# A hybrid decoder step: all products of cached keys and queries on GpSimd, every second low part of the projection's weights on VectorE

## The chip, the cores and the metric

The kernel runs on one core of a Trainium2 chip. Times are device microseconds of one execution; lower is better.

## The reference, cut to what matters

One layer of a decoder for a prompt of 2048 tokens and for 8 sample tokens, each sample with 4096 cached rows. RMSNorm, then one input projection whose columns feed a gated convolution, a forgetting attention of 8 heads and a memory attention of 4 heads; then group norms, an output projection, and a SwiGLU feed-forward. For the samples, the scores of the new query against the cached keys are what the change touches:

```python
p = h @ w_in                                     # (2048 x 1024) @ (1024 x 2568)
...
k_past = cache_k[l, page_table].reshape(B, n_past, FOX_HEADS, HEAD_DIM)
s = jnp.einsum('bqhd,bkhd->bhqk', q, k_all) * scale
s = jnp.einsum('bqhd,bmhd->bhqm', q_m, mem_k) * (HEAD_DIM ** -0.5)
```

All data is float32. The kernel keeps the precision by splitting each matrix into a high part and a low part (the rest) and making three products of them.

## The kernel before

`project_all` is the kernel's first stage, about 537 us long. The weights' columns are cut into six blocks of 428 (`W`). The tokens go in two halves of eight tiles (of 128). A step `n` is one quarter of the contraction (an item of weights, two 128-row pieces of a column block, 856 columns in all) for four token tiles: 24 matmuls. Steps 0 to 47 are the first half, with the sample's own products in every second group of four steps; steps 48 to 95 are the second half; steps 96 to 103 project the memory tokens. A column block lasts eight steps, and its four items are first used in four successive steps. The second half's first column block (steps 48 to 55) is still there from the first half. During steps 44 to 51 the second half's tokens are normalised and turned (transposed on TensorE), during 92 and 93 the memory tokens.

All engines walk the same list of steps, each in its own order and without a common clock:

- SyncE loads item i into one of three raw buffers, six steps ahead of its use, once the low part of item i - 3 is made (L397). It also loads the cached keys: 66 entries (64 groups of four pages, 1 MB each, and two of memory keys) into four buffers, entry g at step 15 + 1.12 g, once entry g - 4 is done (L405). Every entry takes four DMAs.
- ScalarE copies an item to its high part (L576), four steps ahead of its use, and after the evacuation of the group before. It evacuates the products (L603) and stores them.
- The low part, raw minus high, is made by VectorE for items 0 and 4 to 7 (L697) and by GpSimd for all others (L517).
- An entry's product with the query (L528 on GpSimd, L723 on VectorE) is followed by VectorE's reduction over the 64 columns of a head (L730), which frees the buffer (`keys_done`). VectorE walks the reductions at step 15 + 1.12 g + 2.3, GpSimd its products at 15 + 1.12 g + 1. After every eight page entries VectorE adds the scores to a tile (L735).
- GpSimd makes the reciprocal root of each token tile's sum of squares (L508, L510), VectorE applies it (L689), TensorE turns the tile (L841), ScalarE and VectorE split it (L587, L709).
- TensorE waits for the low part of a step's item (L869), which comes after its high part, and for the evacuation of each bank (L875).

Before the change an entry's product is made by GpSimd unless g % 3 is 2, and then by VectorE just ahead of the reduction: 44 on GpSimd, 22 on VectorE.

Of the kernel before, what the change touches and what calls it, by code (L numbers as in the profile page):

```python
# [18 lines left out]
ALU = mybir.AluOpType  # L19
# [16 lines left out]
DB = 8  # L36
# [128 lines left out]
def project_all(nc, c, io, scratch, dec, shared, common, key_pages, last_page, first_head, y_first):  # L165
# [12 lines left out]
    RAWS, SPLIT, XS, OUTS, KEYS = 3, 5, 5, 4, 4  # L178
# [5 lines left out]
    N_ITEMS = 4 * len(LOADED) + MEM_ITEMS  # L184
# [8 lines left out]
    ENTRIES = [("page", g) for g in range(MEM_AT)] + [("mem", m) for m in range(2)] + [("page", g) for g in range(MEM_AT, KEY_GROUPS)]  # L193
# [89 lines left out]
    def key_time(g):  # L283
        return KEYS_FROM + KEYS_PACE * g

    def by_pool(g):
        return g % 3 != 2

    pool_keys = [g for g in range(len(ENTRIES)) if by_pool(g)]
    dve_keys = [g for g in range(len(ENTRIES)) if not by_pool(g)]  # L290
    dve_items = [0, 4, 5, 6, 7]
    pool_items = [item for item in range(N_ITEMS) if item not in dve_items]

    with ExitStack() as ctx:
# [3 lines left out]
        at = RAWS * 2 * W  # L298
# [29 lines left out]
        mem = dec.mem_scores[:].rearrange("p (b t h) -> p b t h", b=DB, t=2)  # L328
# [11 lines left out]
        def shape(slot, item):  # L340
# [2 lines left out]

        names = ("x0 x1 x2 x3 x4 squared var rstd normed h_turned h_hi h_lo gains bias w0 w1 w2 w_hi w_lo_dve w_lo_pool step made evac "
                 "st0 st1 st2 st3 zeroed zero_out ready s_made s_row s_fold s_out s_stored s_kept "
                 "q0 q1 keys0 keys1 keys2 keys3 pool_done prod_done keys_done "
                 "g_turned g_z g_low g_abs g_exp g_ln g_logf g_scan g_tok_made g_off g_offset g_cum g_tok_out g_stored logf_stored gs_x gs_low gs_abs gs_exp gs_ln gs_logf gs_out "
                 "const_filled const_shaped const_done tables same masked scanned offsets cum_made cum_turned row_major qm_in seq seq_max own_in link maxed peak_turned peak_wide all_max shifted head_in")
        with stage(nc, names) as (block, s):
# [13 lines left out]
            def key_product(g):  # L363

                kind, at = ENTRIES[g]
                part = page_k[g % KEYS]
                if kind == "mem":
                    return (part.rearrange("p b (t c) -> p b t c", t=2),
                            q_mem[at][:, 0:4, :].unsqueeze(2).to_broadcast([P, 4, 2, MW]))
                return part, q_row[:, at // 8 % 2, :].unsqueeze(1).to_broadcast([P, 4, FW])  # L370
# [133 lines left out]
            @block.gpsimd  # L504
            def _(pool):
                def rstd_of(u):
                    pool.wait_ge(s.squared, u + 1)
                    pool.tensor_scalar(rstd[:, u:u + 1], ss[:, u:u + 1], 1.0 / D, EPS, ALU.mult, ALU.add).then_inc(s.var, 1)  # L508
                    pool.wait_ge(s.var, u + 1)
                    pool.tensor_tensor(rstd[:, u:u + 1], rstd[:, u:u + 1], c.minus_half[:], ALU.pow).then_inc(s.rstd, 1)  # L510

                def split_lo(item):
                    w = item_width(item)
                    pool.wait_ge(s.w_hi, item + 1)
                    if item >= SPLIT:
                        pool.wait_ge(*released(item - SPLIT))
                    pool.tensor_tensor(lo[:, item % SPLIT, 0:2 * w], raw[:, item % RAWS, 0:2 * w], hi[:, item % SPLIT, 0:2 * w].bitcast(F32),  # L517
                                       ALU.subtract).then_inc(s.w_lo_pool, 1)

                def multiply(g):  # L520
                    kind, at = ENTRIES[g]
                    if kind == "mem":
                        pool.wait_ge(s.qm_in, 16 * DB)
                    else:
                        pool.wait_ge(q_in[at // 8 % 2], 16 * (at // 16 + 1))
                    pool.wait_ge(keys_in[g % KEYS], 64 * (g // KEYS + 1))
                    part, query = key_product(g)
                    pool.tensor_tensor(part, part, query, ALU.mult).then_inc(s.pool_done, 1)  # L528

                fill_constants(pool, c, soft, s)  # L530
                pool.memset(ss[:, SAMPLE:SAMPLE + 1], 1.0).then_inc(s.ready, 1)
                pool.memset(hs[:].bitcast(F32), 0.0).then_inc(s.ready, 1)
                pool.memset(zero, 0.0).then_inc(s.zeroed, 1)
                pool.wait_ge(s.const_shaped, 3)
                pool.tensor_tensor(fold[0:2 * DB, :], c.ident[0:2 * DB, 0:DB], c.ident[0:2 * DB, DB:2 * DB], ALU.add).then_inc(s.ready, 1)
                pool.memset(ones[:], 1.0).then_inc(s.ready, 1)
                table = io.cache_logf.rearrange("l n r h -> (l n) (r h)")
                done = 0
                for n in steps():
                    for u in units_at(square_step, n):  # L540
                        rstd_of(u)
                    if n == -1:
                        pool.wait_ge(s.tables, 48)
                        for g in range(2):
                            pool.indirect_dma_start(page_logf[:, g].rearrange("p r h -> p (r h)"), None, table,
                                                    bass.IndirectOffsetOnAxis(ap=c.page_index[:, g:g + 1], axis=0)).then_inc(c.gathered, 16)
                    if n == 4:
                        pool.wait_ge(s.same, 1)
                        pool.affine_select(out=before[:], in_=head_of[:].unsqueeze(1).to_broadcast([P, NT, FH]), compare_op=ALU.is_gt, fill=0.0, base=0,
                                           pattern=[[FH, NT], [0, FH]], channel_multiplier=-1).then_inc(s.masked, 1)  # L550
                    for item in items_at(n, SPLIT_BEFORE):
                        if item in pool_items:
                            split_lo(item)
                    while done < len(pool_keys) and int(key_time(pool_keys[done])) + 1 <= n:
                        multiply(pool_keys[done])
                        done += 1
                for g in pool_keys[done:]:
                    multiply(g)

            @block.scalar  # L560
            def _(act):
# [122 lines left out]
            def _(dve):  # L684
# [26 lines left out]

                def keys(g):
                    kind, at = ENTRIES[g]
                    if by_pool(g):
                        dve.wait_ge(s.pool_done, pool_keys.index(g) + 1)
                    else:
                        if kind == "mem":
                            dve.wait_ge(s.qm_in, 16 * DB)
                        else:
                            dve.wait_ge(q_in[at // 8 % 2], 16 * (at // 16 + 1))  # L720
                        dve.wait_ge(keys_in[g % KEYS], 64 * (g // KEYS + 1))
                        part, query = key_product(g)
                        dve.tensor_tensor(part, part, query, ALU.mult).then_inc(s.prod_done, 1)  # L723
                        dve.wait_ge(s.prod_done, dve_keys.index(g) + 1)
                    b = at // 8
                    if kind == "page" and at % 8 == 0 and b:

# [23 lines left out]
                done = 0  # L751
# [2658 lines left out]
```

## Time and profile before

| | |
|---|---|
| median of 3 runs | 2715.67 us (2711.28 to 2717.49) |
| profiled execution | 2715.3 us, span 2713.6 us |
| TensorE busy | 2603.3 us (96%) |
| VectorE busy | 1786.7 us (66%) |
| GpSimd busy | 1721.6 us (63%) |
| ScalarE busy | 1253.7 us (46%) |
| DMA | 497 MB, mean 183 GB/s |

Engines in the profile: PE is TensorE's matmul, PEld its weight load, DVE is VectorE, ACT is ScalarE, POOL is GpSimd, SPq is SyncE's queue of DMA issues. Busy shares are over the whole span; the projection is its first fifth. DRAM buffers are named by tensor (`in_w_in`), SBUF ones by tile: `common` holds the raw weights in this stage, `stock` three of the four key buffers and the token tiles, `key_pages` the fourth key buffer.

### The profile page before, as it was taken

To read this page: it belongs to the slowest core of one execution; us is meant where nothing else is said; L and a number is where in the kernel's file an instruction comes from. 1 tells how busy PE (TensorE), PEld (TensorE's weight loads), DVE (VectorE), ACT (ScalarE), POOL (GpSimd) and SP (SyncE) were. 2 spreads that over 40 slices of the span, in tenths; PEclk is the share of its full clock that TensorE was granted. 3 is DMA by queue.
4 is the path that set the end of the run, shared out by engine and by line. 5 is a ranking of instruction groups with operands and counts; after the bars stand their busy time and mean duration, and the time that the engine had idled before them with its cause. 6 is when DMAs were issued, how large, how long until landed. Compare 5 with 4: busy or idle time off the path is not lost. (4 is left out here: it accounts for less than half of the span.)

```text
span 2713.6 us, 42362 instructions
## 1 busy us (share of the span) xinstructions
PE 2603.3 (96%) x14706; PEld 2356.3 (87%) x14706; DVE 1786.7 (66%) x2315; ACT 1253.7 (46%) x2238; POOL 1721.6 (63%) x1004
## 2 busy tenths in 40 slices
PE   8999999989999998899989999999999999999998
PEld 7999898877787777787789998999999997888887
DVE  5365688488888888642376767676776674454564
ACT  4222321377777777744454444444534432222343
POOL 3386687489999999665656766677756660222232
PEclk9999999999999999999999999999999999999999
DMA  6587898666667667785636343534345546755564
GB/s 207 177 256 252 271 294 293 174 183 183 177 177 195 179 181 186 231 263 188 201 105 175 115 133 113 176 115 133 115 125 149 154 109 205 238 174 180 182 227 139
DMA packets 471718, 497.17 MB, mean 183 GB/s; under 512 B 173179, under 2 KB 360566, under 8 KB 470474
## 3 DMA queue, kind: packets, MB, share of 16 engines
q1 hardware_dynamic: 450722, 468.96, 57.6%
q10 hardware_dynamic: 20496, 24.45, 2.6%
q8 instruction: 118, 1.93, 0.3%
q0 software_dynamic: 288, 1.05, 0.1%
q14 instruction: 94, 0.77, 0.1%
HBM read 397.06 MB, written 94.16 MB: 181 GB/s over the span
## 5 line engine op out<-in xcount | busy, mean ns | idle before, releaser
L2877 PE MATMUL ps_gate_up<-h_hi,w_hi 128*128 128x344 f32 (+1 forms) x1584 | 509.7, 322 | 15.8 <-DVE h_lo L2736 12.0
L2878 PE MATMUL ps_gate_up<-h_lo,w_hi 128*128 128x344 f32 (+1 forms) x1584 | 507.2, 320 | 0.0
L2879 PE MATMUL ps_gate_up<-h_hi,w_lo 128*128 128x344 f32 (+1 forms) x1584 | 504.7, 319 | 0.0
L2877 PEld LDWEIGHTS ps_gate_up<-h_hi,w_hi 128*128 128x128 f32 x1584 | 298.7, 189 | 20.1 <-DVE h_lo L2736 12.9
L2879 PEld LDWEIGHTS ps_gate_up<-h_hi,w_lo 128*128 128x128 f32 x1584 | 300.6, 190 | 0.0
L2878 PEld LDWEIGHTS ps_gate_up<-h_lo,w_hi 128*128 128x128 f32 x1584 | 299.2, 189 | 0.0
L881 PE MATMUL ps_proj<-w_hi,h_lo 128*128 128x428 f32 (+1 forms) x800 | 283.6, 355 | 0.0
L2721 DVE TENSOR_TENSOR w_lo<-stock,w_hi 128x2048 fp32r<-128x2048 f32 x64 | 154.7, 2417 | 162.0 <-ACT w_hi L2612 162.0
L1601 DVE TENSOR_TENSOR split_halves<-ps_turned,split_halves 128x512 fp32r<-128x512 f32 (+1 forms) x352 | 210.6, 614 | 66.2 <-ACT split_halves L1485 63.9
L3071 POOL TENSOR_TENSOR stock<-common 128x512 f32<-128x512 f32 x55 | 83.2, 1521 | 268.2 <-DMA common<-in_w_down 267.9
L3273 PE MATMUL ps_down<-wd_hi,split_halves 128*128 128x512 f32 x616 | 241.1, 391 | 6.5 <-DVE wd_lo L3181 6.5
L3274 PE MATMUL ps_down<-wd_lo,split_halves 128*128 128x512 f32 x616 | 240.2, 390 | 0.0
L3275 PE MATMUL ps_down<-wd_hi,act_lo 128*128 128x512 f32 x616 | 240.2, 390 | 0.0
L1485 ACT ACTIVATE split_halves<-ps_turned 128x512 fp32r<-128x512 f32 (+1 forms) x352 | 185.9, 539 | 111.3 <-PE ps_turned L1424 97.2
L2564 POOL TENSOR_TENSOR stock<-common 128x512 f32<-128x512 f32 x64 | 104.2, 1628 | 188.6 <-DVE w_lo L2721 188.6
L3119 ACT ACTIVATE split_halves<-stock 128x768 fp32r<-128x768 f32 (+2 forms) x114 | 83.1, 774 | 294.7 <-PE ps_down L3275 288.7
L1424 PE MATMUL ps_turned<-ident,probs 128*128 128x128 f32 x1216 | 196.4, 279 | 15.7 <-DVE split_halves L1601 9.9
L1424 PEld LDWEIGHTS ps_turned<-ident,probs 128*128 128x128 f32 x1216 | 145.9, 142 | 59.5 <-DVE split_halves L1601 23.1
L3197 DVE TENSOR_TENSOR acc<-acc,ps_down 128x512 f32<-128x512 f32 x96 | 62.3, 684 | 201.4 <-PE ps_down L3275 201.4
L528 POOL TENSOR_TENSOR stock<-stock,q_row 128x2048 f32<-128x2048 f32 x32 | 158.1, 4948 | 31.7 <-DMA stock<-in_cache_k 31.7
L730 DVE TENSOR_REDUCE part_scores<-stock 128x32 f32<-128x2048 f32 x48 | 109.5, 2285 | 96.0 <-POOL stock L528 95.4
L1333 POOL TENSOR_TENSOR common<-common,lead 128x2048 f32<-128x2048 f32 x43 | 156.2, 3633 | 18.3 <-DMA common<-in_cache_v 18.3
(408 smaller groups left out, 7228.5 us busy)
## 6 DMA issues: line engine op xcount, KB each, us to landing
stock<-in_cache_k SPq DMA_DIRECT2D x192, 256.0 KB, 3.4
common<-in_cache_v SPq DMA_DIRECT2D x172, 256.0 KB, 3.0
stock<-act_combined SPq DMA_DIRECT2D x56, 704.0 KB, 4.3
common<-in_w_gate SPq DMA_DIRECT2D x33, 1024.0 KB, 5.4
common<-in_w_up SPq DMA_DIRECT2D x33, 1024.0 KB, 5.9
common<-in_w_down SPq DMA_DIRECT2D x44, 512.0 KB, 5.9
page_v<-in_cache_v SPq DMA_DIRECT2D x84, 256.0 KB, 3.0
common<-in_w_in SPq DMA_DIRECT2D x44, 428.0 KB, 4.7
```

The source lines that it names most:

```text
L528: pool.tensor_tensor(part, part, query, ALU.mult).then_inc(s.pool_done, 1)
L881: mm = pe.matmul(ps[:, bank, 0:w], a_lo, w_hi[:, d, :], start=False, stop=(j == 3 and d == 1))
L1333: pool.tensor_tensor(part.rearrange("p a (h d) -> p a h d", d=HD), part.rearrange("p a (h d) -> p a h d", d=HD), weights.unsqueeze(3).to_b ...
L1424: turned = pe.transpose(out[:, r * P:(r + 1) * P], probs(u.head, QCH * u.ch + r, u.j * P, (u.j + 1) * P), c.ident[:])
L1485: act.activation(a.p_hi[:, m % PARTS, r0 * P:], ps_t[:, bank_of["unit", m], r0 * P:], ACT.Copy).then_inc(s.t_hi, 1)
L1601: dve.tensor_tensor(a.p_lo[:, m % PARTS, r0 * P:], ps_t[:, bank_of["unit", m], r0 * P:], a.p_hi[:, m % PARTS, r0 * P:].bitcast(F32), ALU.s ...
L2877: pe.matmul(acc, a_hi, h_hi[:, d, :], start=d == 0 and name not in ADDS, stop=False, skip_group_check=name in ADDS)
L2878: pe.matmul(acc, a_hi, h_lo[:, d, :], start=False, stop=False, skip_group_check=name in ADDS)
L2879: mm = pe.matmul(acc, a_lo, h_hi[:, d, :], start=False, stop=d == H - 1, skip_group_check=name in ADDS)
L3273: pe.matmul(out, a_hi[:, n % 2, j, :], w_hi[:, slot, :], start=first, stop=False)
L3274: pe.matmul(out, a_hi[:, n % 2, j, :], w_lo[:, slot, :], start=False, stop=False)
L3275: mm = pe.matmul(out, a_lo[:, n % 2, j, :], w_hi[:, slot, :], start=False, stop=end)
```

## The change

All 66 products go to GpSimd, and VectorE keeps the reductions. Of the low parts, those of items 9, 11, ... 51 go from GpSimd to VectorE (18 of 856 columns and 4 of 512), so that VectorE has 27 and GpSimd 25. Buffers, loads and the list of steps stay as they are. One semaphore, `multiplied`, takes the place of two.

```diff
-    def by_pool(g):
-        return g % 3 != 2
-
-    pool_keys = [g for g in range(len(ENTRIES)) if by_pool(g)]
-    dve_keys = [g for g in range(len(ENTRIES)) if not by_pool(g)]
-    dve_items = [0, 4, 5, 6, 7]
+    dve_items = [0, 4, 5, 6, 7] + list(range(9, N_ITEMS, 2))
     pool_items = [item for item in range(N_ITEMS) if item not in dve_items]
@@ gpsimd, multiply(g)
-                    pool.tensor_tensor(part, part, query, ALU.mult).then_inc(s.pool_done, 1)
+                    pool.tensor_tensor(part, part, query, ALU.mult).then_inc(s.multiplied, 1)
@@ gpsimd, at the end of each step
-                    while done < len(pool_keys) and int(key_time(pool_keys[done])) + 1 <= n:
-                        multiply(pool_keys[done])
+                    while done < len(ENTRIES) and int(key_time(done)) + 1 <= n:
+                        multiply(done)
                         done += 1
-                for g in pool_keys[done:]:
-                    multiply(g)
@@ vector, keys(g)
-                    if by_pool(g):
-                        dve.wait_ge(s.pool_done, pool_keys.index(g) + 1)
-                    else:
-                        if kind == "mem":
-                            dve.wait_ge(s.qm_in, 16 * DB)
-                        else:
-                            dve.wait_ge(q_in[at // 8 % 2], 16 * (at // 16 + 1))
-                        dve.wait_ge(keys_in[g % KEYS], 64 * (g // KEYS + 1))
-                        part, query = key_product(g)
-                        dve.tensor_tensor(part, part, query, ALU.mult).then_inc(s.prod_done, 1)
-                        dve.wait_ge(s.prod_done, dve_keys.index(g) + 1)
+                    dve.wait_ge(s.multiplied, g + 1)
```

## Rows read from the trace of the kernel before

**Rows 1.** The page's busy time, share of the span and instructions of each engine.

```profile
PE 2603.3 (96%) x14706; PEld 2356.3 (87%) x14706; DVE 1786.7 (66%) x2315; ACT 1253.7 (46%) x2238; POOL 1721.6 (63%) x1004
```

**Rows 2.** Stretches: length, busy us (instructions) per engine, clock, DMA share, GB/s.

```profile
169.35:210.84 41.49, 41.49 (x212) 39.08 (x211) 24.66 (x13) 8.73 (x14) 31.62 (x9) 1.00 0.82 263
108.80:497.70 388.90, 378.92 (x1950) 359.18 (x1950) 258.70 (x132) 91.64 (x169) 298.06 (x87) 1.00 0.85 275
345.00:382.50 37.50, 37.50 (x196) 36.16 (x196) 30.17 (x15) 7.92 (x16) 31.42 (x10) 1.00 0.93 301
382.50:424.00 41.50, 40.95 (x211) 39.23 (x210) 39.02 (x13) 11.11 (x18) 40.04 (x14) 1.00 0.93 293
424.00:465.00 41.00, 35.84 (x177) 34.19 (x176) 32.17 (x20) 6.12 (x11) 31.10 (x9) 0.96 0.85 276
```

**Rows 3.** Waits, 424 to 450 us: total us, times, longest.

```profile
ACT w_hi L576 <- DMA common<-in_w_in: 17.1, 3, 9.8
...
PEld ps_proj L879 <- POOL w_lo L517: 5.5, 1, 5.5
```

**Rows 4.** Timeline of SyncE's queue, 395 to 445 us: start, us, issues.

```profile
395.61 0.39 SPq L400 DMA_DIRECT2D common<-in_w_in  x1
...
421.00 0.43 SPq L400 DMA_DIRECT2D common<-in_w_in  x1
429.66 3.60 SPq L423 DMA_DIRECT2D stock<-in_cache_k  x4
```

**Rows 5.** Timeline of VectorE, from all over the projection: start, us, instruction.

```profile
51.46 1.04 DVE L697 TENSOR_TENSOR w_lo<-common,w_hi 128x856 fp32r<-128x856 f32 x1
...
292.82 1.28 DVE L689 SCALAR_TENSOR_TENSOR stock<-stock,rstd,gain 128x1024 f32<-128x1024 f32 x1
...
299.73 2.62 DVE L689 SCALAR_TENSOR_TENSOR stock<-stock,rstd,gain 128x1024 f32<-128x1024 f32 x1
...
415.09 4.88 DVE L735 SCALAR_TENSOR_TENSOR lead<-part_scores,lead 128x256 f32<-128x256 f32 x1
...
420.58 6.03 DVE L723 TENSOR_TENSOR stock<-stock,q_row 128x2048 f32<-128x2048 f32 x1
...
505.64 0.67 DVE L709 TENSOR_TENSOR h_lo<-ps_turned,split_halves 128x512 fp32r<-128x512 f32 x1
```

**Rows 6.** Groups of VectorE, 108.8 to 504.5 us: busy us, mean ns, idle before.

```profile
L730 DVE TENSOR_REDUCE part_scores<-stock 128x32 f32<-128x2048 f32 x48 | 109.5, 2285 | 96.0 <-POOL stock L528 95.4
L723 DVE TENSOR_TENSOR stock<-stock,q_row 128x2048 f32<-128x2048 f32 x16 | 53.1, 3317 | 0.0
```

**Rows 7.** Timeline of ScalarE, 380 to 401 us.

```profile
382.50 0.53 ACT L603 ACTIVATE proj_out<-ps_proj 128x428 f32<-128x428 f32 x1 [0.64 <-PE ps_proj L881]
...
384.65 0.92 ACT L576 ACTIVATE w_hi<-common 128x856 fp32r<-128x856 f32 x1 [1.62 <-issue]
...
400.19 0.92 ACT L576 ACTIVATE w_hi<-common 128x856 fp32r<-128x856 f32 x1 [4.04 <-DMA common<-in_w_in]
```

**Rows 8.** Timeline of GpSimd, 180 to 316 us.

```profile
181.36 4.64 POOL L528 TENSOR_TENSOR stock<-stock,q_row 128x2048 f32<-128x2048 f32 x1
185.97 2.03 POOL L517 TENSOR_TENSOR w_lo<-common,w_hi 128x856 fp32r<-128x856 f32 x1
...
312.04 2.65 POOL L517 TENSOR_TENSOR w_lo<-common,w_hi 128x856 fp32r<-128x856 f32 x1 [5.21 <-ACT w_hi L576]
```

**Rows 9.** Groups of GpSimd, 108.8 to 504.5 us: busy us, mean ns, idle before.

```profile
L528 POOL TENSOR_TENSOR stock<-stock,q_row 128x2048 f32<-128x2048 f32 x32 | 158.1, 4948 | 31.7 <-DMA stock<-in_cache_k 31.7
L517 POOL TENSOR_TENSOR w_lo<-common,w_hi 128x856 fp32r<-128x856 f32 x33 | 78.2, 2378 | 25.9 <-ACT w_hi L576 25.9
L528 POOL TENSOR_TENSOR key_pages<-key_pages,q_row 128x2048 f32<-128x2048 f32 x11 | 53.8, 4895 | 22.2 <-DMA key_pages<-in_cache_k 21.9 <-issue 0.3
```

**Rows 10.** Timeline of TensorE at 302 us.

```profile
302.40 0.66 PE L841 MATMUL ps_turned<-ident,stock 128*128 128x128 f32 x4 [2.49 <-DVE stock L689]
```

**Rows 11.** Timeline of TensorE at 508 us.

```profile
508.78 0.60 PE L841 MATMUL ps_turned<-ident,stock 128*128 128x128 f32 x4
```

More of the change, by code:

```diff
@@ L345, in project_all @@
                  "st0 st1 st2 st3 zeroed zero_out ready s_made s_row s_fold s_out s_stored s_kept "
-                 "q0 q1 keys0 keys1 keys2 keys3 pool_done prod_done keys_done "
+                 "q0 q1 keys0 keys1 keys2 keys3 multiplied keys_done "
                  "g_turned g_z g_low g_abs g_exp g_ln g_logf g_scan g_tok_made g_off g_offset g_cum g_tok_out g_stored logf_stored gs_x gs_low gs_abs gs_exp gs_ln gs_logf gs_out "
```

## The prediction

> **What bounds the kernel now.** I read the page first: TensorE is busy for 96% of the span [rows 1], so the time moves only where TensorE waits, and the change touches the projection alone (0 to about 537 us). Next the stretches of the projection's second half, in blocks of eight steps: 345 to 382.5 us is one block, 37.5 us of TensorE without a gap, or 4.69 us a step. The next two contain the losses: TensorE is idle for 0.55 us in 382.5 to 424, and for 5.2 us in 424 to 465, where the granted clock also falls to 0.96 (another 1.6 us) [rows 2]. Together some 7.3 us: that is what the change can win back there.
>
> Then the waits of 424 to 450 us, to see who was late. TensorE waits 5.5 us in one piece, for a low part by GpSimd, but ScalarE's high parts, which come ahead of the low ones, had waited 17.1 us for weights from DRAM [rows 3]. So the loads were late. SyncE's queue says why: after the weight load at 421.00 it issues nothing until 429.66 [rows 4], because the next key load waits for `keys_done`, and VectorE was stuck: an addition of scores took 4.88 us and a product 6.03 us [rows 5]. The same kind of product takes 3.32 us on average beside GpSimd [rows 6], and the shortest are 2.28 us. VectorE waits for a whole GpSimd instruction to end: 6.03 is 3.75 plus 2.28. `tensor_reduce` is untouched by it (2285 ns on average in 48) [rows 6].
>
> The bound is thus a loop: GpSimd or VectorE late, keys done late, SyncE late, weights late, high parts and evacuations late, TensorE idle. GpSimd is busy for 298 of the 388.9 us in which products run [rows 2].
>
> **How late may GpSimd be?** Call S the start of the step at which a block's first new high part is due, four steps before its use. For the block after 382.5: the last tile is evacuated at 382.50, the high part runs 384.65 to 385.57 [rows 7], a low part on GpSimd takes 2.03 [rows 8], so 387.6 is punctual. Only then can SyncE load the block's fourth weights (three raw buffers). Their load went out at 395.61 [rows 4] and the high part began at 400.19 [rows 7], 4.6 us later. ScalarE evacuates after it, and TensorE wants a bank at 382.5 + 4 x 4.69 = 401.2. Taking 0.92 for the high part and 0.5 for one evacuation, the load must leave by 395.1. GpSimd may lag by 7.5 us; beyond, TensorE stalls one for one.
>
> **What the change adds to GpSimd.** 22 products more. Undisturbed a product takes 4.64 us, in a row 4.6 [rows 8]; 22 x 4.6 = 101 us. It loses 22 low parts, of which 16 are within these 388.9 us: 16 x 2.03 = 32.5. VectorE's products no longer hold it up: 44 products at a mean of 4.95 are 0.3 too long each and 33 low parts at 2.38 are 0.35 too long each [rows 9], 24 us. The 16 low parts that VectorE now makes (1.04 each undisturbed [rows 5]), its five normalisations (1.28 each [rows 5]) and small additions hold GpSimd up for some 25. Sum: 298 + 101 - 32.5 - 24 + 25 = 368 us of 388.9, 95% busy. It fits on the whole; what counts is each block.
>
> **The low part's price on VectorE.** No row shows one beside a GpSimd product. The upper bound is that it behaves like the product and the normalisation, and takes GpSimd's turn for 1.05 us; the lower is nothing. I take 1.05, because 2.62 instead of 1.28 [rows 5] was a two-operand VectorE instruction just like it. VectorE's own delay, up to 4.6 us, is covered by the 17 us between a high part and its use.
> By the Trainium skill (SBUF — State Buffer, Who interferes with whom) a VectorE instruction with two SBUF inputs contends with a GpSimd instruction that reads SBUF, one fully blocking the other. By that rule a block costs GpSimd 2.1 us more than without it, which is the value taken here; the product at 6.03 us fits it.
>
> **Block by block in the second half.** GpSimd: 7 products 32.2, two low parts 4.1, two turns to VectorE's low parts 2.1, one small addition 0.3: 38.7 us against TensorE's 37.5, plus 1.2. Waits for keys: a load's way (reduction 2.3, four issues 3.6, landing about 3.4, by the page's issues) is 9.3 us against about 11 us of GpSimd work queued ahead, so nearly hidden; I take 0.5 a block (bounds 0 and 2.5). The block from step 68 adds two rstd pairs (0.75 us each in the timeline) and two normalisations: 4.1.
> Start: S is 345 - 37.5 = 307.5 for step 52; the low part ended at 312.04 + 2.65 = 314.7 [rows 8] where 5.1 behind S is punctual: lag 2.1. Step 60: 2.1 + 1.7 + about 1 for the first key behind the blocked load = 4.8. Step 68: 6.5. Step 76: 6.5 + 5.8 = 12.3, so TensorE stalls 4.8 and the lag stays 7.5. Step 84: 7.5 + 1.7 = 9.2, stall 1.7. Sum 6.5, against 7.3 now: -0.8.
>
> **The first half.** There a block lasts 41.5 us, without a gap [rows 2], as the sample's products run too. 38.7 fits: nothing.
>
> **Turning the second half's tokens (steps 48 to 51).** TensorE waited 2.49 us at 302.40 [rows 10] for the normalisation begun at 299.73, which took 2.62 instead of 1.28 [rows 5]: there is no slack. GpSimd is idler there now, and gets one more product between the rstd of the second and third tile. An encounter costs 0 to 4.6 us; against 1.3 us today I take +1.5 net.
>
> **The tail.** From step 84 on five products remain, 23.0 + one low part 2.0 + VectorE's turns 2.1 after S + 5.1 + 7.5: the last product ends at S + 39.7, the last reduction at S + 42. VectorE then makes the memory tokens' low parts, today at 505.64 [rows 5], and TensorE's turn at 508.78 [rows 11] needs the first. With S = 465 (the end of the last slow stretch [rows 2]) these are S + 40.7 and S + 43.9: 0 to 2 us of loss, I take 0.8. What VectorE sheds (22 products, 16 of them 53 us [rows 6]) is work beside TensorE; its worth is the absence of the 424 us chain, counted already.
>
> **Sum:** -0.8 + 1.5 + 0.8 = +1.5 us. The profiled execution took 2715.3 (span 2713.6), the median of the runs is 0.4 above: 2715.7 + 1.5 = 2717.
>
> **The rivals.** (a) As worked out, one bound traded for another: 2717, between 2711 and 2721; 48%.
> (b) GpSimd becomes the bound of the second half. It decides once GpSimd loses over about 1.5 us a block more than in the sum, above all waiting for keys: with 2.5 us a block the lags are 6.8, 10.5, 15.3 and 11.2 (each cut to 7.5 by a stall), the stalls 3.0 + 7.8 + 3.7 = 14.5. Then -7.3 + 14.5 + 2.5 (turns) + 1 (tail) = +11: 2727. For it: GpSimd already waits 53.6 us for keys (31.7 + 21.9) [rows 9], and each such wait would now delay every product. Against: many of these are waits of an engine ahead of its work. 29%.
> The Trainium skill (GPSIMD Engine Reference, Engine selection) sends elementwise work to VectorE, GpSimd being about twice as slow with two inputs. The rows agree (4.64 against 2.28 us), and that rule would have it end as (b).
> (c) The stalls vanish: VectorE free of products keeps keys and loads punctual, and its low parts cost GpSimd nothing (36.6 a block). The lag stays under 7.5 throughout, step 68's block included, all 7.3 us come back and turns and tail cost nothing: 2708. For it: the one long stall has its root in VectorE's port waits [rows 4, 5]. Against: GpSimd at 95%. 17%.
> (d) The low parts on VectorE come late: in its queue behind a reduction that waits for a lagging product, then up to 4.6 us for GpSimd. It decides from a lag of about 11 us; one stall of 4.6 in each of five blocks gives +23: 2738. 6%.
>
> **The numbers.** A measurement of this kernel tells 0.2%, or 5.4 us, from no change. Faster by more: (c), 0.17. Within: (a), 0.48. Slower: (b) and (d), 0.35. The range takes in (c)'s centre and (b)'s: 2708 to 2729; the likeliest case alone is 2711 to 2721.
>
> **What the profile after would show.** GpSimd 360 to 375 us busy between the first and last product, products near 4.65 us mean (now 4.95), no 6 us product on VectorE, and its low parts at 1.05 to 5.6 us. By (a) TensorE's stalls move to the blocks of steps 76 and 84, with "w_hi waits for weights" ahead of them and the fourth load of a block going out some 7 us after its punctual time; blocks of the first half stay 41.5. By (b) every block from step 68 on exceeds 39 us and GpSimd idles on keys in each. By (c) all blocks are 37.5. By (d) TensorE waits for VectorE's low part. The prediction is wrong if the first half's blocks grow, or if GpSimd's products don't fall to 4.65, since then it is full everywhere.

## The result, and the profile after

The change made the kernel slower: 2730.53 us median (2726.87 to 2743.91, 9 runs) against 2712.71 us (2708.58 to 2723.53, 9 runs) on the same chip, a ratio of 1.0063 [1.005, 1.0076], some 17 us. The forecast was 2717 (+1.5 us), range 2708 to 2729. (In ratios, here and below, one run of e8, 2757.46 us, is left out: it fell in a slower state.) The profiled execution took 2727.4 us (span 2725.7), 12.1 us of span more than the one before.

The page of the kernel after, busy time of each engine [rows 1]:

```profile
PE 2606.6 (96%) x14706; PEld 2357.7 (86%) x14706; DVE 1807.8 (66%) x2315; ACT 1255.4 (46%) x2238; POOL 1775.6 (65%) x1004
```

TensorE's first instruction behind the projection starts at 548.95 us after and at 536.93 before. These 12.0 us are nearly the whole difference of the spans, 12.1. Inside the projection, the stretches of the kernel after, with the columns of [rows 2]:

```profile
169.35:210.84 41.49, 41.49 (x212) 39.08 (x211) 27.72 (x12) 8.74 (x15) 38.28 (x10) 1.00 0.84 268
108.00:509.40 401.40, 385.04 (x1962) 364.08 (x1961) 282.42 (x127) 92.52 (x171) 350.93 (x91) 0.98 0.83 267
343.00:380.84 37.84, 37.84 (x198) 36.50 (x197) 35.52 (x14) 8.12 (x16) 37.84 (x10) 1.00 0.85 266
380.84:424.40 43.56, 39.12 (x194) 37.31 (x193) 29.25 (x13) 9.67 (x17) 38.83 (x14) 0.96 0.77 244
424.40:474.70 50.30, 41.18 (x193) 38.86 (x192) 44.59 (x18) 7.48 (x12) 39.69 (x10) 0.90 0.82 264
474.70:512.40 37.70, 37.60 (x193) 35.97 (x193) 26.39 (x10) 7.48 (x12) 36.13 (x9) 1.00 0.81 272
```

The first half's block has not grown (41.49 us, no gap). For the second half the stretches of [rows 2] can't be compared with these as they stand: 382.50 to 424.00 holds 211 matmuls and 424.00 to 465.00 holds 177, while a block has 194. Cut at the last evacuation of each block, the blocks of steps 68 and 76 before are:

```profile
382.50:420.60 38.10, 37.55 (x194) 35.97 (x193) 35.62 (x13) 9.66 (x16) 36.64 (x14) 1.00 0.93 296
420.60:464.90 44.30, 39.14 (x194) 37.36 (x193) 35.47 (x21) 7.47 (x13) 34.50 (x9) 0.96 0.85 275
```

At the start of step 68's block the kernel after is 1.7 us ahead (380.84 against 382.50). That block takes 43.56 instead of 38.10 (+5.5), the one of step 76 takes 50.3 instead of 44.3 (+6.0), the one of step 84 37.7 instead of 37.35 (+0.4), and another 1.8 come by the stage's end: -1.7 + 5.5 + 6.0 + 0.4 + 1.8 = 12.0. Of waits over 0.5 us, TensorE has before one in each of the two long blocks, 0.55 us at 401.66 and the first one shown here. After, it has the three below (timeline of TensorE, the wait in brackets):

```profile
444.39 0.70 PE L879 MATMUL ps_proj<-w_hi,split_halves 128*128 128x428 f32 x1 [5.16 <-ACT proj_out L603]
```

```profile
403.89 0.44 PE L862 MATMUL ps_proj<-w_hi,split_halves 128*128 128x428 f32 x1 [4.44 <-ACT proj_out L596]
...
448.29 0.69 PE L862 MATMUL ps_proj<-w_hi,split_halves 128*128 128x428 f32 x1 [5.27 <-ACT proj_out L596]
...
458.87 0.53 PE L862 MATMUL ps_proj<-w_hi,split_halves 128*128 128x428 f32 x1 [3.85 <-DVE w_lo L690]
```

The wait at 448.29 is thus not new, it stands in place of the one at 444.39; the first and the third are. All waits of the two blocks are 7.9 us more than before (13.6 against 5.7), and the blocks 11.5 us longer. Most of the rest is the clock: before the first wait the granted clock is 1.00, from 406 to 407 us it is 0.50, the lower of its two levels (1.2 of 2.4 GHz), and from 408 us 1.00 again; between 404 and 408 us 13 matmuls are recorded where the 4 us after have 22. The same comes behind the second wait (0.50 from 450 to 452 us). Behind the 0.55 us before, it stays at 1.00.

**The first wait, followed back.** VectorE in the block ahead of it:

```profile
360.30 4.78 DVE L690 TENSOR_TENSOR w_lo<-common,w_hi 128x856 fp32r<-128x856 f32 x1
365.00 2.27 DVE L713 TENSOR_REDUCE mem_scores<-stock 128x32 f32<-128x2048 f32 x1
367.20 5.27 DVE L690 TENSOR_TENSOR w_lo<-common,w_hi 128x856 fp32r<-128x856 f32 x1
372.39 2.27 DVE L713 TENSOR_REDUCE mem_scores<-stock 128x32 f32<-128x2048 f32 x1
```

The memory products had ended at 359.4 and 364.2, but their reductions started at 365.0 and 372.4, behind two low parts of about 5 us each (1.04 undisturbed [rows 5]). The reductions free the key buffers. Of SyncE's next two key loads the first left at 368.02; the second had to wait for the reduction that ended at 374.66, and was out at 379.00 (377.56 before, where the block started 1.7 us later). The load behind them left at 380.24 instead of 378.80, and GpSimd waited 3.96 us for its key, with a low part queued behind it; before, that wait was 0.80 us. The key came 4.7 us later than before (390.61 against 385.91): 1.4 us of it is the later load, the rest that load's longer way, which no run explains. SyncE's queue, GpSimd and ScalarE:

```profile
368.02 10.98 SPq L418 DMA_DIRECT2D stock<-in_cache_k  x8
...
399.05 0.39 SPq L395 DMA_DIRECT2D common<-in_w_in  x1
```
```profile
382.00 4.65 POOL L523 TENSOR_TENSOR stock<-stock,q_row 128x2048 f32<-128x2048 f32 x1 [0.43 <-DMA stock<-in_cache_k]
390.61 4.61 POOL L523 TENSOR_TENSOR stock<-stock,q_row 128x2048 f32<-128x2048 f32 x1 [3.96 <-DMA stock<-in_cache_k]
...
397.00 2.03 POOL L512 TENSOR_TENSOR w_lo<-common,w_hi 128x856 fp32r<-128x856 f32 x1
```
```profile
402.42 0.92 ACT L569 ACTIVATE w_hi<-common 128x856 fp32r<-128x856 f32 x1 [5.31 <-DMA common<-in_w_in]
```

The low part ends at 399.03. By the prediction's rule 380.84 + 5.1 = 385.9 was punctual: a lag of 13.1 us. The block's fourth weights leave at 399.05, 0.02 us later, the high part follows at 402.42, an evacuation behind it, and TensorE goes on at 403.89.

**The second and third wait.** At step 76 VectorE has a chain of six small operations on the sample's own scores (L763 to L769; L780 to L786 before). Timeline of VectorE before, 433 to 436 us, then after, 436 to 459 us:

```profile
433.23 0.67 DVE L780 TENSOR_TENSOR common<-common 8x512 f32<-8x512 f32 x1
...
435.01 0.21 DVE L786 TENSOR_TENSOR wide<-wide,small 8x64 f32<-8x64 f32 x1
```
```profile
436.05 4.50 DVE L763 TENSOR_TENSOR common<-common 8x512 f32<-8x512 f32 x1
440.59 1.89 DVE L764 TENSOR_TENSOR small<-lead,past_sum 8x8 f32<-8x8 f32 x1
442.41 0.67 DVE L765 TENSOR_REDUCE small<-common 8x8 f32<-8x512 f32 x1
443.11 3.86 DVE L766 TENSOR_SCALAR wide<-ident 8x64 f32<-8x64 f32 x1
446.90 4.55 DVE L767 SCALAR_TENSOR_TENSOR small<-small 8x8 f32<-8x8 f32 x1
451.48 2.00 DVE L769 TENSOR_TENSOR wide<-wide,small 8x64 f32<-8x64 f32 x1
453.52 2.29 DVE L713 TENSOR_REDUCE part_scores<-stock 128x32 f32<-128x2048 f32 x1
455.72 3.10 DVE L690 TENSOR_TENSOR w_lo<-common,w_hi 128x856 fp32r<-128x856 f32 x1
```

2.0 us before (433.23 to 435.22), 17.4 after (436.05 to 453.48). An operation on 8 x 8 values takes 4.55 us (446.90 to 451.45) because it waits for GpSimd to finish a product (446.89 to 451.43). Behind the chain stand a reduction, and the low part for which TensorE waits at 458.87. The wait at 448.29 started at 443.0, while the chain ran; the profile after shows late weights ahead of it (a high part at 446.81 had waited 3.82 us for them). Whether the chain or the first lag has a part in it is for the runs to say.

**The stage's end.** 1.66 of the last 1.8 us are a wait that no block shows. TensorE waits there for the maxima of the scores, and in VectorE's queue these stand behind the low part of the last memory item, which GpSimd made before (then the maxima were ready at 513.97):

```profile
540.40 0.69 DVE L690 TENSOR_TENSOR w_lo<-common,w_hi 128x512 fp32r<-128x512 f32 x1 [3.02 <-ACT w_hi L569]
...
541.34 0.21 DVE L798 TENSOR_TENSOR maxima<-maxima,wide 8x64 f32<-8x64 f32 x1
```
```profile
541.61 0.31 PE L910 MATMUL ps_gates<-ident,maxima 128*96 128x128 f32 x1 [1.66 <-DVE maxima L798]
```

GpSimd's products, 100 to 530 us, as in [rows 9], and VectorE's low parts:

```profile
L523 POOL TENSOR_TENSOR stock<-stock,q_row 128x2048 f32<-128x2048 f32 x48 | 229.1, 4789 | 21.3 <-DMA stock<-in_cache_k 21.3
```
```profile
L690 DVE TENSOR_TENSOR w_lo<-common,w_hi 128x856 fp32r<-128x856 f32 x17 | 72.0, 4237 | 22.2 <-ACT w_hi L569 22.2
```

### The profile page after: what moved, and what is told of

It is laid out like the page before. It is cut to its first block and busy times, and to the rows that moved or that the text cites. A ratio compares the mean times of both kernels' runs of the same rounds, so it can differ in the third digit from the quotient of the medians.

```text
span 2725.7 us, 42362 instructions
## 1 busy us (share of the span) xinstructions
PE 2606.6 (96%) x14706; PEld 2357.7 (86%) x14706; DVE 1807.8 (66%) x2315; ACT 1255.4 (46%) x2238; POOL 1775.6 (65%) x1004
## 3 DMA queue, kind: packets, MB, share of 16 engines
q0 software_dynamic: 288, 1.05, 0.1%
## 5 line engine op out<-in xcount | busy, mean ns | idle before, releaser
L523 POOL TENSOR_TENSOR stock<-stock,q_row 128x2048 f32<-128x2048 f32 x48 | 229.1, 4789 | 21.3 <-DMA stock<-in_cache_k 21.3
L862 PE MATMUL ps_proj<-w_hi,split_halves 128*128 128x428 f32 (+1 forms) x400 | 147.2, 368 | 14.9 <-ACT proj_out L596 10.8
```

Source lines behind the costliest of these rows:

```text
L523: pool.tensor_tensor(part, part, query, ALU.mult).then_inc(s.multiplied, 1)
```

## The experiments

Four theories. **A**: VectorE's small operations with two SBUF inputs, above all the chain of step 76, each stand behind a product. **B**: GpSimd's work per block is the bound. **C**: the moved low parts are late by themselves. **D**, formed after the first runs: VectorE gets no turn while GpSimd has no break. All ratios are to the kernel before, measured on the same chip, with a 95% interval.

### Which half of the change costs?

**e1_low_only**: before, with the moved low parts alone.
```diff
-    dve_items = [0, 4, 5, 6, 7]
+    dve_items = [0, 4, 5, 6, 7] + list(range(9, N_ITEMS, 2))
```


> Only the low parts of items 9, 11, ... 51 go to VectorE; products stay two to one. Theory A (GpSimd is so full that each small two-operand VectorE instruction stands behind a whole product; the chain of step 76 above all): GpSimd keeps its pauses, so the chain at step 76 stays near 2 to 6 us, and the time is within 5 us of before. Theory B (GpSimd's work per block, 38.7 us against 37.5, is the bound): less work on GpSimd, 2 to 5 us faster than before. Theory C (low parts on VectorE come late by themselves): TensorE waits for VectorE's low part and it is 10 us or more slower than before.

**e2_products_only**: after, with `dve_items = [0, 4, 5, 6, 7]`: the products alone.

> Only the products go to GpSimd; it keeps its low parts. Theory A: the chain of step 76 still takes some 15 us, 10 to 15 us slower than before, about like the whole change. Theory B: a block of the second half costs GpSimd 7 x 4.6 + 4 x 2.03 = 40.3 us, 2.8 more than TensorE's 37.5, and more work than the whole change has: clearly slower than the whole change, by 5 us or more. Theory C: like before.

e1: 2715.83 us, 1.0007 [0.9993, 1.0021]. e2: 2738.93, 1.0094 [1.0065, 1.0122]. The low parts alone cost nothing that can be told, though they took 3.24 us each in e1's profile: C, that they cost 10 us by themselves, is out. They do bring the wait at the stage's end: 1.56 us at 529.19 in e1, none in e2. The products cost some 25 us alone, and moving low parts with them gives about 8 us back, though the intervals of e2 and of after overlap. e2 overloads GpSimd in a block (7 x 4.64 + 4 x 2.03 = 40.6 of 37.5 us), so B may have a share there. It also showed something that no theory had, an addition of scores on VectorE of 11.66 us:

```profile
163.13 11.66 DVE L718 SCALAR_TENSOR_TENSOR lead<-part_scores,lead 128x256 f32<-128x256 f32 x1
```

### The chain of step 76 (A)

**e3_after_chain_late** and **e4_before_chain_late**: the chain 20 steps later, when the products are done; in after and in before.
```diff
-                    if n == OWN_AT:
+                    if n == 96:
```


> The whole change, and the chain of seven small VectorE instructions of step 76 moved to step 96, behind the last key reduction. Theory A: the chain takes 2 us there beside an idle GpSimd, the stalls at 448 and 459 us shrink by 6 to 9 us in all, the one at 404 us stays; about 8 us faster than the whole change. Theory B and theory C: no change against the whole change within 2 us.

> The kernel before with the same chain moved to step 96. There it took only 2 us at step 76. Theory A: 0 to 2 us faster than before. Theories B and C: same as before. It shows whether moving the chain by itself is worth anything where GpSimd has pauses.

e3: 2735.61, 1.0078 [1.0054, 1.0102]. e4: 2715.32, 1.0000 [0.9986, 1.0015]. e3's profiled execution took 2719.8 us, had no wait near 459, and waits of 3.70 and 3.98 at 403.32 and 447.66. So the chain makes the third wait of the profile after, and at most 1.3 us of the second. But the median gained nothing where 8 us were expected: 2719.78 to 2743.92 us, a spread of 24 us, and the profiled execution is the fastest of the six. A holds for the profile shown; for the median it isn't shown.

### GpSimd's load (B)

**e5_all_low**: after, all low parts from item 8 on made by VectorE; a block on GpSimd is then 7 x 4.64 = 32.5 us, and 36.7 with four turns for VectorE's low parts at the prediction's 1.05, under TensorE's 37.5.
```diff
-    dve_items = [0, 4, 5, 6, 7] + list(range(9, N_ITEMS, 2))
+    dve_items = [0, 4, 5, 6, 7] + list(range(8, N_ITEMS))
```


> The whole change, and all low parts of items 8 to 51 on VectorE, none of them on GpSimd. GpSimd's block: 7 x 4.6 + 4 turns of 1.05 to VectorE + 0.3 = 36.7 us against TensorE's 37.5. Theory B (GpSimd's work per block is the bound): the lag shrinks instead of growing, within 5 us of the kernel before, so about 12 us faster than the whole change. Theory A (reductions held up behind small two-operand instructions that wait for the port; their number doubles): as slow as the whole change or slower, 2730 to 2745. Theory C (VectorE's low parts come late): slower than the whole change.

2737.04, 1.0067 [1.0042, 1.0093]: no gain with 2 us less of GpSimd's time in each block. In e5's profile GpSimd is busy for 311.2 us of 108 to 509.4 us (350.9 after) and waits 88.9 us for keys (32.1 after). B as the sole bound is out. What less work on GpSimd is worth by itself e5 doesn't say, as it gives VectorE more instructions that wait.

**e6_front_pace**: after, with the key entries denser in the first half, whose blocks are 41.5 us, and sparser in the second.
```diff
-        return KEYS_FROM + KEYS_PACE * g
+        return KEYS_FROM + 1.06 * g if g < 38 else KEYS_FROM + 1.06 * 38 + 1.2 * (g - 38)
```


> The whole change, with the same 66 entries spread otherwise over the same steps: every 1.06 steps up to entry 38, every 1.2 steps after it. In the second half that is 6.7 entries a block, 30.7 + 4.1 + 2.1 + 0.3 = 37.2 us of GpSimd against 37.5. Theory B: most of the loss goes, 8 to 15 us faster than the whole change, if the first half's blocks (7.5 entries, 41.0 against 41.5) hold. Theory A: each small instruction still meets a product, 0 to 4 us faster.

2752.11, 1.0134 [1.0111, 1.0157], the worst of all, where B expected a gain of 8 to 15 us. VectorE, then GpSimd in the first half of e6's profile:

```profile
179.65 20.96 DVE L690 TENSOR_TENSOR w_lo<-common,w_hi 128x856 fp32r<-128x856 f32 x1
```
```profile
179.34 9.23 POOL L523 TENSOR_TENSOR stock<-stock,q_row 128x2048 f32<-128x2048 f32 x2
188.50 2.05 POOL L512 TENSOR_TENSOR w_lo<-common,w_hi 128x856 fp32r<-128x856 f32 x1
190.50 4.64 POOL L523 TENSOR_TENSOR stock<-stock,q_row 128x2048 f32<-128x2048 f32 x1
195.09 4.62 POOL L523 TENSOR_TENSOR key_pages<-key_pages,q_row 128x2048 f32<-128x2048 f32 x1
```

A low part of 1.04 us lasts 20.96 us, and ends at 200.61, 0.9 us after the last of five GpSimd instructions (199.71) that follow each other without a break. With `w_lo`, reductions, key loads and weight loads all stood still behind it; TensorE waited 1.83 us at 200.66 for this low part. e6's longest wait of TensorE is another, 9.29 us at 457.98, so how much of e6's loss the 20.96 us make isn't shown. This is where D comes from.

**e7_short_products**: after, products of the cached pages over 448 of 512 columns; one head's are left out.
```diff
+                    if kind == "page":
+                        part, query = part[:, :, 0:448], query[:, :, 0:448]
```


> The whole change, but the products of page entries cover 448 of 512 columns (one head's product is left out); loads and reductions are whole. A product is then about 4.05 us, a GpSimd block 7 x 4.05 + 6.5 = 34.9 us. Theory B: within 5 us of the kernel before. Theory A: the waits for the port are 12% shorter, the small instructions still meet products: over 8 us slower than the kernel before.

**e8_tiny_low**: after, VectorE's low parts of items 9 and up over 4 columns of each piece; the rest is left out.
```diff
-                    w = item_width(item)
+                    w = item_width(item) if item < 9 else 4
```


> The whole change, but VectorE's low parts of items 9, 11, ... 51 cover 4 of 856 columns (the rest is left out), so they cost GpSimd next to nothing; VectorE's wait for a running product stays. Theory B: GpSimd's block is 36.8 us, under 37.5: within 6 us of the kernel before. Theory A in the form that VectorE's own waits (up to 4.6 us each, in front of the reductions) do the harm: no faster than the whole change by more than 4 us.

e7: 2722.82, 1.0024 [1.0012, 1.0037]. e8: 2730.53, 1.0051 [1.0027, 1.0075]. A product an eighth shorter gives back some 11 of the 17 us. That is less work for GpSimd and a shorter wait for VectorE at once, and at 7.8 us over before it lies between what B (within 5) and A (over 8) expected: e7 doesn't tell them apart. A low part that does next to nothing gives nothing that can be told, and still takes 4.57 us on average, so its own 1.04 us is hardly the price, its waiting is. e8's profile has the clearest case. VectorE, GpSimd and TensorE:

```profile
346.70 19.90 DVE L785 TENSOR_SCALAR gate_low<-gate_low 128x128 f32<-128x128 f32 x1
```
```profile
335.21 13.83 POOL L523 TENSOR_TENSOR stock<-stock,q_row 128x2048 f32<-128x2048 f32 x3
348.96 4.66 POOL L523 TENSOR_TENSOR key_pages<-key_pages,q_row 128x2048 f32<-128x2048 f32 x1
353.57 2.06 POOL L512 TENSOR_TENSOR w_lo<-common,w_hi 128x856 fp32r<-128x856 f32 x1
355.57 4.55 POOL L523 TENSOR_TENSOR stock<-stock 128x2048 f32<-128x2048 f32 x1
360.07 4.50 POOL L523 TENSOR_TENSOR stock<-stock,lead 128x2048 f32<-128x2048 f32 x1
364.52 1.99 POOL L512 TENSOR_TENSOR w_lo<-common,w_hi 128x856 fp32r<-128x856 f32 x1
```
```profile
369.05 0.48 PE L903 MATMUL ps_gates<-ident,gate_logf 128*128 128x128 f32 x1 [11.93 <-DVE gate_logf L789]
```

VectorE started at 346.70 and was done at 366.60; GpSimd's unbroken row ended at 366.51, and TensorE stood 11.93 us. The same profile has a low part of 8 columns at 17.76 us. This execution took 2744.69 us, 14 over e8's median.

### Breaks in GpSimd's row (D)

**e10_yield**: after, GpSimd waits for the end of its own product, which leaves 0.08 us between two instructions.
```diff
                     pool.tensor_tensor(part, part, query, ALU.mult).then_inc(s.multiplied, 1)
+                    pool.wait_ge(s.multiplied, g + 1)
```


> The whole change, and GpSimd waits for each product's own end (a wait on `multiplied`) before it issues its next instruction. Theory D (a two-operand VectorE instruction gets no turn while GpSimd's instructions follow one another without a break, so that one wait can last 12 to 21 us; a break gives it its turn): no VectorE instruction over about 6.5 us, a narrower spread of times, and several us faster than the whole change: 2715 to 2727. Theory B (GpSimd's work is the bound): 66 small breaks make it slower than the whole change by some 5 us, 2735 to 2740.

**e11_halves**: after, each product in two halves of two pages, with such a wait behind each.
```diff
-                    pool.tensor_tensor(part, part, query, ALU.mult).then_inc(s.multiplied, 1)
+                    for h in range(2):
+                        pool.tensor_tensor(part[:, 2 * h:2 * h + 2], part[:, 2 * h:2 * h + 2], query[:, 2 * h:2 * h + 2], ALU.mult).then_inc(s.multiplied, 1)
+                        pool.wait_ge(s.multiplied, 2 * g + h + 1)
...
-                    dve.wait_ge(s.multiplied, g + 1)
+                    dve.wait_ge(s.multiplied, 2 * g + 2)
```


> The whole change with each product in two instructions of half the size (2.3 us), and GpSimd waiting for the end of each. Theory D with theory A (the length of a wait matters too): VectorE waits 2.3 us at most plus its own work, the chain of step 76 takes under 10 us, faster than the kernel with breaks alone. Theory B: 132 breaks and starts, slower than the whole change by 5 us or more.

**e12_before_yield**: before, with the wait of e10 (`pool.wait_ge(s.pool_done, ...)` behind each GpSimd product).

> The kernel before with a wait for its own end behind each of GpSimd's 44 products. Its profiled execution had no VectorE wait over 6.4 us. Theory D: 0 to 4 us faster than before, if unprofiled executions had long waits too, and a narrower spread (before: 2709 to 2727). Theory B: same or slower by 2 us.

e10: 2724.13 (2720.53 to 2728.86), 1.0044 [1.003, 1.0059]. e11: 2721.92 (2719.99 to 2722.76), 1.0035 [1.0022, 1.0049]. e12: 2715.13, 1.001 [1.0, 1.0019]. B expected the added wait to cost 5 us; the kernel is faster by about 5 instead. The intervals of e10 and of after overlap, that of e11 lies just below. e10's profiled execution is like that of after: 2727.5 us, TensorE's waits 4.70, 4.27 and 3.90 us, no VectorE instruction over 5.7 us in either. So the gain must lie in the executions without a profile, and their spread speaks for D. Here and below, the kernels with all products on GpSimd have a spread of 3 to 9 us with breaks, and of 11 to 37 without, in 5 to 12 runs each. Single waits of up to a product stay, 4.28 us mean for a low part in e10. With halves this mean is 2.22 us:

```profile
L691 DVE TENSOR_TENSOR w_lo<-common,w_hi 128x856 fp32r<-128x856 f32 x17 | 72.8, 4280 | 20.5 <-ACT w_hi L570 20.5
```
```profile
L692 DVE TENSOR_TENSOR w_lo<-common,w_hi 128x856 fp32r<-128x856 f32 x17 | 37.7, 2215 | 19.2 <-ACT w_hi L571 19.1
```

The kernel before gains nothing by it in the median. In its profile no VectorE instruction takes over 6.43 us (a product, 2.28 undisturbed).

**e13_after_again**: the kernel after once more, one profile, to see whether its own runs have long waits.

> The changed kernel once more, for a second profile. Theory D: where the execution takes over 2732 us, at least one VectorE instruction with two operands in SBUF lasts over 9 us; where it takes about 2727 us, none does. Theory B: the difference lies in GpSimd's waits for keys, with no such VectorE instruction.

2724.43 us; the longest low part 5.33 us, the longest instruction of VectorE 5.63. That agrees with D, which expects no long wait in an execution of about 2727 us or less, but doesn't test it: the long waits were never caught in a profile of the unchanged kernel after, whose two profiled executions are both at the low end of its times. This one, on e10's chip, is also as fast as e10's median, which leaves the 5 us of e10 less sure than those of e11.

**e17_before_halves**: before, with the halves and waits of e11.

> The kernel before, with GpSimd's 44 products in halves and a break behind each half. VectorE's products then wait 2.3 us at most instead of up to 4.6. If port waits on VectorE make the 7 us of stalls there: 2 to 6 us faster than the kernel before. If not: same, or 2 us slower through the breaks.

2715.41, 0.9997 [0.9986, 1.0008]: no version of before gains, as with e4 and e12.

### What is left behind the breaks

**e14_halves_chain** is e11 with the chain at step 96, **e15_yield_chain** e10 with it, **e16_yield_all_low** e10 with all low parts from item 8 on made by VectorE (the edits of e3 and e5).

> Half-size products with breaks (0.35% slower than the kernel before, without the move), and the chain of small VectorE instructions moved from step 76 to 96. If the chain is what remains: 4 to 8 us faster than with half-size products alone, 2714 to 2718. If GpSimd's work per block remains: no gain over 2 us, as the chain took only 8 us in that kernel.

> Whole products with a break behind each (0.44% slower than the kernel before, without the move), and the chain moved to step 96. If the chain (15.7 us there) is what remains: 6 to 10 us faster than with breaks alone, within 0.2% of the kernel before. If GpSimd's work remains: the stall at 404 us stays and the others move, gain under 3 us.

> Whole products with a break behind each, and all low parts of items 8 to 51 on VectorE. GpSimd's block is 36.7 + 0.6 us of breaks, under TensorE's 37.5. If GpSimd's work per block is what remains: 5 to 10 us faster than with breaks alone. If VectorE's queue behind its port waits remains (twice as many low parts, each up to 5.6 us, in front of reductions): slower than with breaks alone.

e14: 2724.42, 1.0034 [1.0022, 1.0046]. e15: 2724.14, 1.0026 [1.0015, 1.0038]. e16: 2729.15, 1.0057 [1.0042, 1.0072]. With breaks the chain may be worth some 5 us (1.0044 to 1.0026, intervals overlap), with short waits nothing. e16 is B's last test: GpSimd is busy for only 315.0 us of 108 to 509.4 us and the kernel has no gain against e10, if anything a loss, as VectorE's queue gets more instructions that wait. In its profile TensorE waits 4.38 us at 362.21 for a scan by VectorE (3.53 in e5's, nothing of the kind in after's) and 3.97 us at 460.36 for a low part by VectorE.

**e18_keys_first**: e15, with the reductions ahead of VectorE's low parts in each step.
```diff
-                    for item in items_at(n, SPLIT_BEFORE):
-                        if item in dve_items:
-                            split_lo(item)
...
+                    for item in items_at(n, SPLIT_BEFORE):
+                        if item in dve_items:
+                            split_lo(item)
```


> Breaks, the chain at step 96, and within each step VectorE makes the key reductions before the low part. If low parts in front of reductions make the remaining stalls: the stall at 404 us (5.0 there) shrinks below 3 and it is 2 to 5 us faster than without the swap. If GpSimd's occupation makes them: same within 2 us, or slower, as the low parts themselves come later.

**e19_norm_late**: e15, with the normalisations of the memory tokens at step 90, away from step 71's block.
```diff
-            load_step[u], square_step[u], normal_step[u] = 54, 68, 71
+            load_step[u], square_step[u], normal_step[u] = 54, 68, 90
```


> Breaks, the chain at step 96, and the memory tokens' two normalisations at step 90 instead of 71. If that pair (8.6 us beside products) holds up the reductions before the stall at 448 us: that stall shrinks from 3.6 to under 1 us and it is 2 to 4 us faster. If not: the stall stays, same within 2 us.

e18: 2719.72 (before 2716.31 on that chip), 1.0016 [1.0007, 1.0024]. e19: 2721.29, 1.0019 [1.0009, 1.003]. In e18 the wait of 4.98 us at 404.72 of e15 is 1.70 us, but the low parts are now late themselves:

```profile
420.15 0.72 PE L863 MATMUL ps_proj<-w_hi,h_hi 128*128 128x428 f32 x1 [4.24 <-DVE w_lo L691]
```

e19 has no wait near 448 (3.63 us in e15), and a new one of 2.51 us at 503.32, for the late normalisation. Both trade one wait for another. The interval of e18 lies below that of e10, but each overlaps that of e15, so the single steps between them are only indicated. From after (1.0063) to e18 (1.0016), whose intervals lie well apart, 13 of the 17 us are recovered by changing only when VectorE gets its turn and in which order it works. GpSimd has the same products and low parts as in after, and is busy for 357.3 us of 108 to 509.4 us, not less. No version beats the kernel before.

## Why the prediction was wrong

**The step that failed** is "VectorE's own delay, up to 4.6 us, is covered by the 17 us", and with it "Waits for keys [...] I take 0.5 a block". The price on VectorE was bounded by single waits and set against the low part's own use. But VectorE's queue is in order, and what is due behind a low part, a small addition or the chain is a reduction, hence `keys_done`, SyncE and the weights. With all products on GpSimd, nearly every instruction with two SBUF inputs meets one: low parts 4.24 us mean, the chain 17.4 us instead of 2.0 (it wasn't counted at all). In the profiles of e2, e6, e7 and e8 single waits last 11 to 21 us; that the slower executions of after have them too is likely by their spread, and wasn't seen. GpSimd's waits for keys in the blocks of steps 60 to 84 were 16.6 us, about 4 a block (21.1 us before).

Point by point:
- **The bound, a loop through keys and loads: right** for the two long blocks. The rule of lateness held as well, within 1.2 us: at step 68 a lag of 13.1 us less the allowed 7.5 gives a stall of 5.6; measured 4.44. The lag was forecast at 6.5; the rest is the 4 us wait for a key and two products instead of one ahead of the low part.
- **The clock: left out of the forecast's stalls.** The 7.3 us to be won back held 1.6 us of low clock, the 6.5 us set against them were waits alone. Like against like, the waits are 5.7 and 6.5: +0.8 instead of -0.8, and the clock's share on top. Measured, the waits of the two blocks grew by 7.9 us and the blocks by 11.5.
- **GpSimd's work: right in kind, too high.** 350.9 us of a stretch of 401.4 (87%) instead of 368 of 388.9. Products 4.79 and 4.90 us mean instead of 4.65. By the prediction's own sign GpSimd would then be "full everywhere"; at 87% it isn't. Low parts on VectorE do take a turn: the product at 371.52 took 5.46.
- **The first half: right** for the profile (41.49). In e6, with more keys there, TensorE waits 1.83 us in it.
- **Turning the tokens: wrong sign.** TensorE waited 0.58 us at 300.73 instead of 2.49 [rows 10], and 0.63 instead of 0.28 for the tile before; +1.5 was forecast, -1.6 measured.
- **The tail: another reason.** 0.8 us were taken for late reductions. The last one started at 514.07, VectorE made the memory tokens' low parts from 517.44 on, and TensorE had no wait for them. The loss behind step 84's block, 1.8 us, is nearly all the wait for the maxima behind the last low part (1.66 us, in e1 1.56), which no term of the sum held.
- **"All 7.3 us" to be won back** were those of one execution. e12's profiled execution has a wait of 1.31 us at 441 instead of 5.16, but it is also its fastest (2709.40), so what that wait weighs in the median stays open.

**The rivals.** (b) gave 2727, nearest to the 2730.5 measured, and some of its signs are there (43.56 and 50.30 us blocks, waits for keys). Its reason isn't: the stretch behind them took 37.70 us, GpSimd was busy for 87%, e5 and e16 unloaded it without gain, and e18 gained without unloading it. That (b)'s number is near is luck. (d)'s sign, TensorE waiting for VectorE's low part, is there once with 3.85 us. (c) is refuted. What happened is (d)'s mechanism, VectorE waiting on GpSimd, through (b)'s path, the keys.

The Trainium skill (SBUF — State Buffer, Who interferes with whom) says that a `tensor_reduce` never contends on this chip and that an instruction with one SBUF input, outside the two-port modes, does not. The trace agrees: reductions 2280 ns mean in 48, and a low part of the tokens, with one input in PSUM, 690 ns mean in 10. By the same section the engine that comes second is blocked for the whole instruction of the other. That differs: the low part of 20.96 us in e6, with two SBUF inputs, spans five instructions of GpSimd, and the measurement decides. The `TENSOR_SCALAR` of 19.90 us in e8 has one input tile and spans six; in which mode it ran no row shows.

**Still open:** how much of the median's 17 us comes from the long waits of D (e10's 5 us is the nearest figure, and its interval overlaps that of after), how the rest divides into chain, order and normalisations, how much a lighter GpSimd alone gives (e7), and the last 4 us of e18, of which 1.63 may be the wait at the stage's end, which its profile has too.

## What to carry to other kernels

Where two engines hold each other up, as VectorE and GpSimd do here, price work moved to one by what it does to the other's queue: count every instruction with two SBUF inputs on VectorE, of any size, at up to one GpSimd instruction and now and then at several, and ask what is due behind it, in this kernel keys, weights and, at the stage's end, the maxima. Where GpSimd must be nearly full, shorter instructions with a break behind each were worth some 8 us of 17 here. Look at the spread of the runs, not only at the profiled execution: here that was near the fast end, and the kernels without breaks spread most. And cut stretches at the same event in both kernels before you compare them.

## What the runs showed of the hardware

- A VectorE instruction with two SBUF inputs can be passed over at several ends of GpSimd instructions in a row: 20.96 us in e6, 17.76 and 13.37 for low parts of 8 columns in e8, 12.22 in e7, 11.66 in e2; and so can a `TENSOR_SCALAR`, 19.90 us in e8. Each of them ended when GpSimd's unbroken row did or within 1 us of it. In the profile after it got its turn at the first such end (at 364.14 the GpSimd low part took 2.84 instead of 2.03 us, VectorE's ended at 365.08). What decides between the two isn't known. No profile of a kernel with a gap of 0.08 us behind each product (e10 to e12, e14 to e19) has such a wait; neither have the two profiles of after.
- After a wait of TensorE of 4 to 5 us its granted clock was at 0.50, the lower level, for some microseconds (406 to 407, 450 to 452 us after); after one of 0.55 us it stayed at 1.00.
- The size of the VectorE instruction doesn't matter: 8 x 8 values took 4.55 us instead of 0.15. A `TENSOR_SCALAR` with one input tile and constants waited as well (3.86 us for 8 x 64, 19.90 for 128 x 128).
